# A lead array for the first products, 14 warm products, three bank pairs for the up projections

### Which function is being tuned?

```python
x = x + diff_attention(rms_norm(x, attn_norm_g), w_qkv, ..., w_o)   # 8 heads, rotary, two softmaxes
x = x + conv_ffn(rms_norm(x, ffn_norm_g[0]), w_up[0], ..., w_down[0])
x = x + short_conv_mixer(rms_norm(x, conv_norm_g), w_in, conv_w, w_out)
x = x + conv_ffn(rms_norm(x, ffn_norm_g[1]), w_up[1], ..., w_down[1])
return rms_norm(x, final_norm_g)

def conv_ffn(h, w_up, conv_w, conv_b, w_down):
    u = dwconv3(h @ w_up, conv_w) + conv_b       # three taps along the tokens
    gate, val = split(u, 2)
    return (silu(gate) * val) @ w_down           # 1024 -> 2 x 2816 -> 1024
```

### What does the change do?

A new input array, `lead`, holds per partition 256 columns of the key weight of head 1, the eight gains of the first norm, 256 columns of the key weight of head 0, and tile 0 of x. SyncE's queue loads the gains, the weight of head 0 and the first half of the tile in one transfer, then the weight of head 1, then the rest of the key weights and tiles 3 to 7; ScalarE's queue loads the second half of tile 0 and tiles 1 and 2. The array of parameters is loaded after x. ScalarE rounds the weight of head 0 ahead of the tile. The warm products are 14 for 22. The up projections rotate over three pairs of banks for two, and `dense` over four banks for two. At the end the sum of squares of the first half enters ScalarE's logarithm as its bias, and the two halves of the output are stored by two queues.

```diff
 WK_FIRST = X_SPLIT * P
-PE_WARM = 22
+
+L_GAIN = WK_FIRST
+L_WK = L_GAIN + KT
+L_X = L_WK + WK_FIRST
+N_LEAD = L_X + S
+PE_WARM = 14
 ROWS_POOL = 13
...
         Xr = at("Xr", [P, KT, S], o_s)
+        lead = at("lead", [P, N_LEAD], o_s - 4 * L_X)
+        lead_wk = [lead[:, c:c + WK_FIRST] for c in (L_WK, 0)]
         lams = at("lams", [P, 6 * HD], o_s + 32 * K)
...
+        def raw_x(kt, tokens):
+            return lead[:, L_X + tokens.start:L_X + tokens.stop] if kt == 0 else Xr[:, kt, tokens]
+
+        def gcol_first(kt):
+            return lead[:, L_GAIN + kt:L_GAIN + kt + 1]
+
         def ffn_col(l, f, kind, c):
...
         wk_first_hi, wk_first_lo = sem("wk_first_hi"), sem("wk_first_lo")
-        wk_first_landed = [sem(f"wk_first_landed{h}") for h in range(2)]
+        lead_landed, wk_first_landed = sem("lead_landed"), sem("wk_first_landed")
         wv_lo = [sem(f"wv_lo{i}") for i in range(2)]
...
         def dense_ps(s, m):
-            return bank(O_BANK[m] if s == 0 else m % 2)[:, 0:W - 2 * s]
+            return bank(O_BANK[m] if s == 0 else (0, 1, 6, 7)[m % 4])[:, 0:W - 2 * s]
...
-            sp.dma_start(par[:, 0:C_FFN], params_in[:, 0:C_FFN]).then_inc(gains_in, 16)
-            load_wk_part(0, slice(0, WK_FIRST), wk_first_landed[0])
-            load_x(0)
-            load_wk_part(1, slice(0, WK_FIRST), wk_first_landed[1])
-            load_x(1)
+            sp.dma_start(lead[:, L_GAIN:L_X + HALF], lead_in[:, L_GAIN:L_X + HALF]).then_inc(lead_landed, 16)
+            sp.dma_start(lead[:, 0:L_GAIN], lead_in[:, 0:L_GAIN]).then_inc(wk_first_landed, 16)
             load_wk_part(0, slice(WK_FIRST, D), wk_landed[0])
-            load_x(2)
             load_wk_part(1, slice(WK_FIRST, D), wk_landed[1])
...
                 load_x(kt)
+            sp.dma_start(par[:, 0:C_FFN], params_in[:, 0:C_FFN]).then_inc(gains_in, 16)
             load_wv(0)
...
                 unit(U_DOWN[1] + f, rows_in[f], D)
-            for i in range(2):
-                cols = slice(i * HALF, (i + 1) * HALF)
-                sp.wait_ge(final_made[i], 1)
-                sp.dma_start(out[:, cols], Yo[:, cols]).then_inc(stored, 16)
+            sp.wait_ge(final_made[1], 1)
+            sp.dma_start(out[:, HALF:D], Yo[:, HALF:D]).then_inc(stored, 16)
             sp.wait_ge(stored, 32)
...
                             pe.wait_ge(x_new, KT * s)
-                        else:
-                            pe.wait_ge(x_new, KT * s + m - 1)
+                        elif m > 3:
+                            pe.wait_ge(x_new, KT * s + m - 3)
                     for kt in kts:
...
                     unit_ready(pe, u)
-                    if p > 1:
-                        pe.wait_ge(raw_made, (l * FT + p - 1) * 2)
+                    if p > 2:
+                        pe.wait_ge(raw_made, (l * FT + p - 2) * 2)
                     elif l == 0 and p == 0:
                         pe.wait_ge(x_new, 6)
-                    b = 2 + 2 * (p % 2)
+                    b = 2 + 2 * (p % 3)
                     if p == 0:
...
                 act.wait_ge(x_lo, 2 * kt + 2)
-                act.activation(Xr[:, kt, :], Xr[:, kt, :], ACT.Square).then_inc(sq_made, 1)
+                act.activation(Xr[:, kt, :], raw_x(kt, slice(0, S)), ACT.Square).then_inc(sq_made, 1)
...
+            act.dma_start(lead[:, L_X + HALF:N_LEAD], lead_in[:, L_X + HALF:N_LEAD]).then_inc(x_landed[0][1], 16)
+            for kt in range(1, 3):
+                n = S // len(x_landed[kt])
+                for i, landed in enumerate(x_landed[kt]):
+                    act.dma_start(Xr[:, kt, i * n:(i + 1) * n], x_in[kt, :, i * n:(i + 1) * n]).then_inc(landed, 16)
             act.preload_act_table_set("natural_log_exp_and_others")
-            act.wait_ge(gains_in, 16)
+            act.wait_ge(lead_landed, 16)
             for kt in range(KT):
                 for half in range(2):
+                    if kt == 0:
+                        if half == 1:
+                            act.wait_ge(wk_first_landed, 16)
+                        act.activation(Wkh[half][:, 0:WK_FIRST], lead_wk[half], ACT.Copy).then_inc(wk_first_hi, 1)
                     tokens = slice(half * HALF, (half + 1) * HALF)
-                    act.wait_ge(x_landed[kt][half % len(x_landed[kt])], 16)
-                    act.activation(XGh[:, kt, tokens], Xr[:, kt, tokens], ACT.Copy, scale=gcol(0, kt)).then_inc(x_hi, 1)
-                    if kt == 0:
-                        act.wait_ge(wk_first_landed[half], 16)
-                        act.activation(Wkh[half][:, 0:WK_FIRST], Wkr[half][:, 0:WK_FIRST], ACT.Copy
-                                       ).then_inc(wk_first_hi, 1)
+                    if (kt, half) != (0, 0):
+                        act.wait_ge(x_landed[kt][half % len(x_landed[kt])], 16)
+                    act.activation(XGh[:, kt, tokens], raw_x(kt, tokens), ACT.Copy, scale=gcol_first(kt)
+                                   ).then_inc(x_hi, 1)
                 if kt in (1, 2):
...
                 square(kt)
+            act.wait_ge(gains_in, 16)
             act.wait_ge(xo_in, 16)
...
                 act.wait_ge(ss_sum, 1)
-                act.activation(ss[:, 3:4], ss[:, 2:3], ACT.Ln, bias=epsb[:, 0:1], scale=1.0 / D).then_inc(ss_ln, 1)
+                act.wait_ge(ss_made, 2)
+                act.activation(ss[:, 3:4], ss[:, 1:2], ACT.Ln, bias=ss[:, 2:3], scale=1.0 / D).then_inc(ss_ln, 1)
                 act.wait_ge(ss_ln, 1)
...
                 act.activation(Yo[:, 0:HALF], Yg[:, :], ACT.Copy, scale=ss[:, 3:4]).then_inc(final_made[0], 1)
+                act.wait_ge(final_made[0], 1)
+                act.dma_start(out[:, 0:HALF], Yo[:, 0:HALF]).then_inc(stored, 16)
...
             dve.memset(ones[:, :], 1.0).then_inc(const_set, 1)
-            dve.wait_ge(gains_in, 16)
+            dve.wait_ge(lead_landed, 16)
...
                 dve.wait_ge(x_hi, 2 * kt + half + 1)
-                dve.scalar_tensor_tensor(out=XGl[:, kt, tokens], in0=Xr[:, kt, tokens], scalar=gcol(0, kt),
+                dve.scalar_tensor_tensor(out=XGl[:, kt, tokens], in0=raw_x(kt, tokens), scalar=gcol_first(kt),
                                          in1=XGh[:, kt, tokens].bitcast(F32), op0=ALU.mult, op1=ALU.subtract
...
                 dve.wait_ge(wk_first_hi, h + 1)
-                dve.tensor_tensor(Wkl[h][:, c], Wkr[h][:, c], Wkh[h][:, c].bitcast(F32), ALU.subtract
+                dve.tensor_tensor(Wkl[h][:, c], lead_wk[h], Wkh[h][:, c].bitcast(F32), ALU.subtract
                                   ).then_inc(wk_first_lo, 1)
...
                         dve.wait_ge(up_done, 2 * g + kind + 1)
-                        dve.tensor_tensor(raw[p % 2][kind][:, 0:n], bank(2 + 2 * (p % 2) + kind)[:, 0:n],
+                        dve.tensor_tensor(raw[p % 2][kind][:, 0:n], bank(2 + 2 * (p % 3) + kind)[:, 0:n],
                                           Rm[:, own(s)], ALU.mult).then_inc(raw_made, 1)
...
             dve.wait_ge(ss_made, 1)
+            dve.tensor_scalar(ss[:, 2:3], ss[:, 0:1], 1.0 / D, EPS, ALU.mult, ALU.add).then_inc(ss_sum, 1)
             dve.tensor_tensor(Yg[:, :], bank(0), g_row[:, 0:HALF], ALU.mult).then_inc(half_gained, 1)
             dve.wait_ge(ss_made, 2)
-            dve.tensor_tensor(ss[:, 2:3], ss[:, 0:1], ss[:, 1:2], ALU.add).then_inc(ss_sum, 1)
             dve.wait_ge(ss_r, 1)
...
         consts = np.concatenate([fixed, np.broadcast_to(inside, (P, W))], axis=1)
-        in_maps.append({"x": np.ascontiguousarray(xt[:, order].reshape(KT, P, S)),
+        tokens = xt[:, order].reshape(KT, P, S)
+        lead = np.concatenate([shared["wk"][1][:, 0:WK_FIRST], norms[0:KT].T, shared["wk"][0][:, 0:WK_FIRST], tokens[0]],
+                              axis=1)
+        in_maps.append({"lead": np.ascontiguousarray(lead), "x": np.ascontiguousarray(tokens),
                         "positions": np.ascontiguousarray(a["positions"][0][order]),
...
     args = []
-    for name in ("x", "positions", "params", "consts", "lams", "wq", "wk", "wv", "wo", "up", "down", "rows", "cin", "cout", "final_g"):
+    for name in ("lead", "x", "positions", "params", "consts", "lams", "wq", "wk", "wv", "wo", "up", "down", "rows", "cin", "cout", "final_g"):
         v = in_maps[0][name]
```

More of the change, by code:

```diff
@@ L85, in wait, with build @@
         eng.wait_ge(sem, value)
-def build(nc, x_in, positions, params_in, consts_in, lams_in, wq_in, wk_in, wv_in, wo_in, up_in, down_in, rows_in,
+def build(nc, lead_in, x_in, positions, params_in, consts_in, lams_in, wq_in, wk_in, wv_in, wo_in, up_in, down_in, rows_in,
           cin_in, cout_in, final_g, out):
```

### What did one profiled run look like?

One profiled execution on the slowest core, in us unless ns is written; L12 is line 12 of the kernel. 1 busy time (PEld: TensorE's weight loads), 2 busy tenths in 40 slices (PEclk: granted clock), 3 DMA queues, 4 the chain that ended last, 5 costly groups with the idle time before them and its releaser, 6 DMA issues.

```text
span 564.6 us, 9607 instructions; the slowest of 8 cores (560.2 to 564.6 us)
## 1 busy us (share of the span) xinstructions
PE 553.1 (98%) x3970; PEld 504.8 (89%) x3970; DVE 340.2 (60%) x614; ACT 206.7 (37%) x359; POOL 52.4 (9%) x65
## 2 busy tenths in 40 slices
PE   7999999999999999999999999999999999999996
PEld 6788978888898888899999999999999999999884
DVE  2679887889889678542455554000343165588893
ACT  3884323334441424233433332001001254454582
POOL 0000000000000000004000000111000300055550
PEclk9999999999999999999999999999999999999999
DMA  7987501121520122069999999999999899644570
GB/s 180 320 203 246 131 0 37 39 74 39 185 75 1 39 55 95 0 197 323 344 335 340 341 337 324 291 341 340 326 335 366 309 279 288 217 150 150 184 227 37
DMA packets 20715, 114.36 MB, mean 203 GB/s; under 512 B 2624, under 2 KB 4288, under 8 KB 11456
## 3 DMA queue, kind: packets, MB, share of 16 engines
q1 hardware_dynamic: 20672, 113.76, 63.3%
HBM read 109.03 MB, written 0.52 MB: 194 GB/s over the span
## 4 chain that ended last, share of the span: by engine, by line
PE 84%; DVE 5%; DMA 5%; ACT 3%; SPq 1%; issue 1%; DVEq 0%
PE PS L694 36%; PE PS L443 12%; PE PS L502 11%; PE PS L673 10%; PE PS L562 3%; PE PS L630 3%; PE PS L529 3%; DMA rot<-rot 2%; DMA Xr<-x 2%; PE PS L732 2%; PE PS L733 2%; PE PS L731 2%; DVE Xr L1055 2%; DVE Kb L1116 1%; ACT XGh L819 1%; ACT Xr L803 1%
## 5 line engine op out<-in xcount | busy, mean ns | idle before, releaser
L694 PE MATMUL PS<-XG,ring 128*128 128x134 f32 (+2 forms) x1792 | 204.6, 276 | 1.2 <-issue 1.1
L694 PEld LDWEIGHTS PS<-XG,ring 128*128 128x128 f32 x1792 | 203.4, 190 | 1.9 <-issue 1.9
L1227 DVE SCALAR_TENSOR_TENSOR T<-raw,par,T 128x132 f32<-128x132 f32 (+1 forms) x176 | 68.8, 438 | 10.3 <-ACT T L952 7.6
L952 ACT ACTIVATE T<-raw,par 128x132 f32<-128x132 f32 (+1 forms) x88 | 41.8, 491 | 48.2 <-DVE raw L1215 48.2
L1215 DVE TENSOR_TENSOR raw<-PS,Rm 128x134 f32<-128x134 f32 (+1 forms) x88 | 24.5, 291 | 57.7 <-PE PS L694 43.1
L673 PE MATMUL PS<-H,ring 128*128 128x132 f32 (+1 forms) x480 | 54.7, 276 | 0.5 <-DVE XO L1196 0.5
L673 PEld LDWEIGHTS PS<-H,ring 128*128 128x128 f32 x480 | 54.2, 190 | 0.8 <-issue 0.8
L502 PE MATMUL PS<-Wvh,XGh 128*128 128x512 f32 x128 | 52.4, 410 | 0.0
L502 PE MATMUL PS<-Wvh,XGl 128*128 128x512 f32 x128 | 50.1, 391 | 0.0
L502 PE MATMUL PS<-Wvl,XGh 128*128 128x512 f32 x128 | 50.0, 391 | 0.0
L443 PE MATMUL PS<-XGh,Wkh 128*128 128x512 f32 x128 | 44.0, 405 | 2.1 <-ACT Wkh L822 1.9
(11 more groups left out here) (131 smaller groups left out, 727.9 us busy)
## 6 DMA issues: line engine op xcount, KB each, us to landing
ring<-up SPq DMA_DIRECT2D x44, 1024.0 KB, 24.0
ring<-cin SPq DMA_DIRECT2D x8, 1536.0 KB, 38.2
ring<-down SPq DMA_DIRECT2D x8, 1408.0 KB, 28.2
ring<-rows SPq DMA_DIRECT2D x22, 512.0 KB, 4.2
Wvr<-wv SPq DMA_DIRECT2D x4, 1024.0 KB, 13.8
rot<-rot SPq DMA_DIRECT2D x32, 128.0 KB, 2.3
Xr<-x SPq DMA_DIRECT2D x6, 512.0 KB, 13.0
Wkr<-wk SPq DMA_DIRECT2D x6, 512.0 KB, 3.9
```

Source lines behind the costliest of these rows:

```text
L694: ins = pe.matmul(bank(b)[:, 0:W - 2 * s], ring[u % SLOTS][:, c:c + P], XG[:, kt, own(s)], start=kt == 0, stop=kt == KT - 1)
L952: act.activation(T[p % 2][kind][:, 0:n - 2], raw[p % 2][kind][:, 1:n - 1], ACT.Identity, bias=ffn_col(l, p, kind, 3), scale=ffn_col(l, p, ...
L1227: dve.scalar_tensor_tensor(out=t, in0=raw[p % 2][kind][:, off:off + n - 2], scalar=ffn_col(l, p, kind, c), in1=t, op0=ALU.mult, op1=ALU.ad ...
```

### How long did it take before?

| | |
|---|---|
| time, median of 3 runs | 566.32 us (565.8 to 566.83) |
| profiled execution | 566.42 us |
| its span on the slowest core (core 5) | 564.6 us |
| spans of the eight cores | 560.2 to 564.6 us |
| TensorE (PE) busy | 553.1 us, 98% |
| VectorE (DVE) busy | 340.2 us, 60% |
| ScalarE (ACT) busy | 206.7 us, 37% |
| GpSimd (POOL) busy | 52.4 us, 9% |
| HBM read | 109.03 MB, 194 GB/s over the span |

### Faster or slower?

Change in run time: -0.56%.

The changed kernel takes 563.33 us (median of 4 runs, 562.86 to 563.82) against 566.58 us of the kernel before on the same chip: a ratio of 0.9944, 95% interval 0.9928 to 0.9959, or 3.25 us less (2.3 to 4.1). Executions in which half of the cores showed a lower granted clock are left out of every median, ratio and difference of this document, and a ratio is worked out from all the others of both kernels, not from the two medians. Its profiled execution took 563.3 us; the slowest core, again core 5, has a span of 561.5 us for 564.6.

A forecast was written before the change was run, and what follows sets the result against it. TensorE was taken as the bound, busy 553.1 of 564.6 us, so only its gaps could be won. Start 2.3, middle 1.4 and end 0.5 us sum to 4.2 us, giving 562.1 us, between 559.8 and 564.8.

The forecast's parts named there:

- Start: Opening of the kernel: earlier first product and earlier third tile of x, together about 2.3 us kept.
- first product: TensorE's first product, at 9.85 us before: expected 1.5 to 3 us earlier.
- third tile: Arrival of the third tile of x, at 16.54 us before: expected 1 to 3 us earlier.
- The warm products end: Warm-up: the 28 warm matmuls should end near 5.7 us, by the 6.80 us that 44 took.
- The gap ahead of the first product: TensorE's idle time between warm-up and first product, 1.93 us before: expected to stay about as long.
- whatever the first three tiles gain is carried to the end: From the opening to the kernel's end: the gain of those tiles of x persists, about 2.3 us kept.
- TensorE never waits long after the start: After the first tiles of x: no long TensorE waits, the reason given for keeping the opening's gain.
- Middle: Up projections and dense output: a third bank pair and four dense banks remove waits, about 1.4 us.
- The two waits for the banks: Ahead of L694, at the third pair of up projections, norm unfinished: 1.1 us, nearly all removed by a third bank pair.
- 0.5 us for `dense`: Dense output at L673: four banks remove a wait of 0.5 us.
- End: Output stores: two queues, with a short VectorE addition, gain about 0.5 us.
- The way to the other side: At the opening: first transfer no earlier, gap some 3 us, slow products, late third tile: 567.8 us; slower 0.08.

### Why was the prediction right, and where its steps were not?

The forecast was 562.1 us, 4.2 less than before; measured were 563.33 us, 3.25 less. The direction was right and the time lay in the range. The main cause of the gain is twofold. The rotation of banks makes every core 1.6 us faster between the start of the first up projection and the last product (290.75 us for 292.32 on core 5): 1.0 from the four banks of `dense`, 0.6 from the third pair of the up projections. About 1.5 us are left for the start: 1.45 us on the slowest core in the two profiles, and 0.85 us (0.1 to 1.6) with the start changed alone. That gain is for the most part one of the slowest core alone: with only the start changed, the span of the slowest core fell from 564.36 to 563.58 us (mean over the executions), while the mean of all eight cores stayed, at 562.11 us for 561.97. With the whole change the mean of the eight fell by 2.1 us on another chip (560.15 for 562.24), of which 1.6 are the banks and 0.1 the end; some 0.4 us are left for the start. What kept the gain from being larger is that 1.6 us of the 1.9 that the third pair saved in the second up projection went into a new wait for GpSimd, which makes the remainders of 13 of the 22 rows of the last weights. The same kernel with one row moved from GpSimd to VectorE does not have that wait, needs 1.6 us less from the second up projection to the last product, and took 562.11 us.

**Start: first product right, third tile right on the slowest core only.** Forecast were a first product 1.5 to 3 us earlier and a third tile of x 1 to 3 us earlier. On core 5 they came 2.57 and 2.36 us earlier. In the mean of the eight cores the first product came 2.24 us earlier, but the third tile 0.31 us (14.19 us for 14.50), and on four cores it came later. Core 7, before and after:

```profile
13.36 1.34 ACT L819 ACTIVATE XGh<-Xr,par 128x512 fp32r<-128x512 f32 x2 [1.69 <-DMA Xr<-x]
```

```profile
14.48 1.34 ACT L837 ACTIVATE XGh<-Xr,lead 128x512 fp32r<-128x512 f32 x2 [1.24 <-DMA Xr<-x]
```

The cores' third tiles lay between 13.13 and 16.54 us before and lie between 13.88 and 14.48 us after, so core 5 gained most by having been last. Why the change draws them together stays open: no run separates the lead array, the second queue and the shorter warm-up.

The warm products end at 6.32 us, not 5.7 (the 6.80 us of 44, taken in proportion, would even give 5.45), because the first ones are the slow ones: the 28 that are left take 5.20 us, only 1.6 less than the 44. The gap ahead of the first product was said to stay as long; it fell from 1.93 to 0.97 us on core 5. With it went the slow products behind it, on this core. TensorE in the stretch from 11.4 to 14.5 us (window, us, busy us and instructions, granted clock as a share, share of DMA, GB/s), core 5, before:

```profile
11.40:14.50 3.10, 3.10 (x8) 0.50 1.00 295
```

and after:

```profile
11.40:14.50 3.10, 2.97 (x14) 1.00 1.02 344
```

Before the change the granted clock was 0.50 there, the lower of the two levels (1.2 GHz of 2.4), after an idle gap of 1.93 us; after the change, with a gap of 0.97 us and others of at most 0.35, it stayed at 1.00. The length of the gap alone does not tell which of the two follows: in the same execution of the changed kernel core 0 fell to 0.50 after a gap of 1.24 us, and before the change core 1 stayed at 1.00 after one of 1.66.

**Start: "whatever the first three tiles gain is carried to the end", wrong.** This step failed: 2.3 us were to be kept; 1.45 were on core 5, and 0.07 in the mean of the eight cores at the first up projection. In the mean most of it was gone before the first values (0.45 us left of 2.24): the first tile came earlier, the third hardly did. On core 5 it went behind the values. The forecast held that TensorE never waits long after the start, but before the change it did wait there, on core 5 for the column maxima:

```profile
PE PS L536 <- DVE colmax L1143: 1.0, 1, 1.0
```

They end a chain that was on the path of core 5 before the change as well: the value weights land, ScalarE rounds and VectorE splits them, VectorE adds the squares of x, only as those sums are done are 3 MB of query weights loaded, and the swap of the first keys, 128 KB a piece, stands behind them in the same queue and lands 12.8 us after its issue. The value weights gained less than the first tiles: ScalarE, which did not wait for them before, now waits 0.49 and 0.45 us for their two halves, and the second half is split at 32.88 us for 34.44, 1.56 us ahead and not 2.3. So VectorE makes the last rotated queries and the column maxima 1.4 us earlier, not 2.3, and TensorE waits 0.5 us for the former and 1.05 us for the latter (1.04 before). With the swap issued ahead of the query weights, at 39.10 us and not 45.24, it landed 3.7 us after its issue, VectorE's wait for it (1.60 us on core 5) and TensorE's 1.1 us for `colmax` were gone on every core, and the kernel took 562.68 us beside 563.65.

**Middle: the sum was near (1.4 forecast, 1.6 measured), which is luck, as neither of its terms was.** The two waits for the banks were put at the start of the up projections, where the norm is unfinished, and taken as 1.1 us gained. This step failed: their place is at the very end of the second one, and what they cost was not gained. TensorE before, core 5 (start us, us, line, count, idle before and its releaser):

```profile
499.81 18.59 PE L694 MATMUL PS<-XG,ring 128*128 128x130 f32 x165
518.92 3.81 PE L694 MATMUL PS<-XG,ring 128*128 128x130 f32 x32 [0.52 <-issue]
523.32 3.81 PE L694 MATMUL PS<-XG,ring 128*128 128x130 f32 x32 [0.58 <-issue]
```

The last two of its 22 pairs are late. A pair is 32 instructions at 0.112 us, 3.57 us, but these two start 4.40 us apart: the wait shown as 0.58 us cost 0.83. At the start of the stage there is a wait too, so short that the views list none for TensorE. VectorE evacuates the value products of the fourth pair 15.04 us after the stage began before the change, and 14.72 us after it, each time as soon as TensorE has made them:

```profile
461.27 0.29 DVE L1215 TENSOR_TENSOR raw<-PS,Rm 128x130 f32<-128x130 f32 x1 [0.87 <-PE PS L694]
```

```profile
458.21 0.29 DVE L1234 TENSOR_TENSOR raw<-PS,Rm 128x130 f32<-128x130 f32 x1 [0.55 <-PE PS L702]
```

That is 0.32 us, and the first up projection gains the same 0.3. In the second one the third pair saved 1.89 us (78.76 for 80.65): 0.32 at its start, 0.83, and so some 0.74 for the wait shown as 0.52. The 1.6 us at its end are what was lost again, the 0.3 us at either start are what stayed.

VectorE sets most of the 4.40 us; for 0.71 us of each pair it waits for ScalarE, which rounds a row in between. Its four tap instructions of a pair, before, in the first half of that stage and in the second:

```profile
486.69 1.32 DVE L1227 SCALAR_TENSOR_TENSOR T<-raw,par,T 128x128 f32<-128x128 f32 x4
...
506.54 2.88 DVE L1227 SCALAR_TENSOR_TENSOR T<-raw,par,T 128x128 f32<-128x128 f32 x4 [0.71 <-ACT T L952]
```

Between the two GpSimd has begun its rows (492.69 us). From there TensorE runs 0.8 us a pair ahead of VectorE, and two pairs of banks hold out until the twentieth. With three it never stops, but the rows that the next stage needs are still made one per 4.40 us until the up projection's VectorE work ends, and TensorE uses one per 1.39 us. It reaches the thirteenth before GpSimd has made it. The remainders on GpSimd after (start us, us, count, idle before):

```profile
529.49 2.40 POOL L360 TENSOR_TENSOR row_lo<-ring,row_hi 128x1024 fp32r<-128x1024 f32 x1 [2.04 <-ACT row_hi L988]
533.93 8.16 POOL L360 TENSOR_TENSOR row_lo<-ring,row_hi 128x1024 fp32r<-128x1024 f32 x3 [2.04 <-ACT row_hi L988]
```

and TensorE at that row:

```profile
542.24 0.47 PE L739 MATMUL PS<-row_hi,Hh 128*128 128x512 f32 x1 [1.38 <-POOL row_lo L360]
```

GpSimd ends at 542.09 us, TensorE starts at 542.24. Before the change GpSimd ended at 545.12 and TensorE was at that row at 545.33: there were 0.2 us of slack, so all but a little of what TensorE won ahead of it had to become a wait. GpSimd's chain ends 98.9 us after the second up projection began with two pairs of banks, and 98.6 us with three: it gains the 0.3 us of the stage's start and no more. With 12 rows and three pairs the stretch from the second up projection to the last product fell from 112.4 to 110.8 us, with 12 rows and two pairs it stayed at 112.7.

The other term, 0.5 us for `dense`, was half of what it brought: 39.60 us for 40.10 in the first and 14.29 for 14.79 in the second, on every core. In the second, before the change:

```profile
431.44 3.73 PE L673 MATMUL PS<-H,ring 128*128 128x130 f32 x32
435.43 10.96 PE L673 MATMUL PS<-H,ring 128*128 128x130 f32 x96 [0.26 <-DVE XO L1196]
```

32 instructions at the 0.112 us that they take undisturbed (14.29 us by 128) are 3.57 us; the next group starts 3.99 us later. The wait shows 0.26 us and costs 0.42.

**End: 0.5 us forecast, 0.1 measured.** The step that two queues save half of the 0.82 us of issue was mis-sized; what the issue saved did not reach the end. The 0.1 us came ahead of the stores: the first is issued 2.52 us after the last product's start, for 2.65 before. The two stores after:

```profile
558.39 0.39 ACTq L1006 DMA_DIRECT2D y<-Yo  x1
558.49 0.35 SPq L445 DMA_DIRECT2D y<-Yo  x1
```

The two halves are issued 0.1 us apart, and the span still ends 3.1 us after the first of them, as before (564.6 - 561.54 and 561.5 - 558.39). The issues with their landing, last 16 us, before:

```profile
y<-Yo SPq DMA_DIRECT2D x2, 256.0 KB, 2.2
```

and after (KB each, us to landing):

```profile
y<-Yo ACTq DMA_DIRECT2D x1, 256.0 KB, 2.5
y<-Yo SPq DMA_DIRECT2D x1, 256.0 KB, 2.6
```

What the second issue gained its landing lost: the same 0.52 MB went out over the same engines at some 400 GB/s. The Trainium skill says so on the page "DMA: Bandwidth & Descriptors", section "Issuing engines are not separate DMA queues": starting transfers from several engines at once saves only the sequencer's time. These rows agree.

**The way to the other side**, a first transfer that lands no earlier and a third tile that is late, did not come about on the slowest core: the lead landed by 6.11 us, and the gap ahead of the first product became shorter. Its late third tile did come on four other cores, by up to 1.1 us. Its 567.8 us is no sum of stated terms.

### What carries over to other kernels?

A wait that goes away on TensorE is a gain only as far as the next consumer's other inputs come earlier too: before counting it, take the engine that paces those inputs, here GpSimd's rows, one per 4.40 us and with 0.2 us of slack, and see when they would be done. Read the price of a wait from the distance of two starts against the undisturbed pace, not from the idle time shown, which was some two thirds of it here. And a small transfer that a chain waits for belongs ahead of megabytes in its queue: pieces of 128 KB landed after 3.7 us in front of the query weights and after 12.8 us behind them. Last, look at all cores before a gain at the start is credited: the slowest one gained 1.45 us here, the mean of the eight 0.07.

### What did the hardware show unexpectedly?

GpSimd's subtraction of two SBUF tensors (128x1024, 2.36 us) and VectorE's instructions with two SBUF inputs hold each other up. VectorE's four taps took 1.32 us without GpSimd's rows and 2.88 us with them. The remainders `row_lo` on both engines after the change (count: shortest, median and longest ns; first and last start):

```profile
L360 POOL TENSOR_TENSOR row_lo<-ring,row_hi x13: 2351/2357/3362, 489.6 to 538.7; 128x1024 fp32r<-128x1024 f32 x13
L360 DVE TENSOR_TENSOR row_lo<-ring,row_hi x9: 1210/1214/3402, 536.9 to 549.9; 128x1024 fp32r<-128x1024 f32 x9
```

VectorE's longest, 3402 ns, is 2.19 us over its median, nearly one whole instruction of GpSimd; GpSimd's longest is 1.0 us over its own and is the row that TensorE waited for. The Trainium skill, page "SBUF — State Buffer", section "Who interferes with whom", describes it: the two engines share one pair of ports, taken as an exclusive lock, and a VectorE instruction with two SBUF inputs contends with a GpSimd instruction that reads SBUF. The durations here agree. That the 4.40 us per row come from this lock is read from the taps' two durations; no run here took GpSimd off those rows altogether.
